# Convolution and rotary shuffle moved to VectorE, recurrence pieces in batches of four

## What was changed

The convolution becomes, per chunk of 512 columns, one multiply-and-add-constant and four multiply-adds on VectorE, issued in three portions (Ca, Cb, Cc). The rotary swap becomes a `stream_shuffle` on VectorE straight from PSUM, and the product with the sine table moves from VectorE to GpSimd, ahead of the sum there. The 14 recurrence pieces go in four batches (4, 4, 4, 2): one exponential of 128x2048 where the batch has one direction, squares two pieces at a time, one root of 128x2048. The squares of the attention output are summed in the instruction that makes them. The order lists of all engines are written anew; the last piece of the output projection lists, from unit 1085 on, is as before, and the output projection begins at unit 1052 instead of 1074.

```diff
-BATCHES = [(0, 1, 2), (3, 4, 5), (6, 7, 8), (9, 10, 11), (12, 13)]
+BATCHES = [(0, 1, 2, 3), (4, 5, 6, 7), (8, 9, 10, 11), (12, 13)]
...
-            def rope_swap(k, kind, h, g):
-                read_out(e, SWAP[kind], h, g)
-                mm(fbank(k), pmat, qb, True, True).then_inc(s_pe_fill, 1)
-            def lru_conv(k, j, c):
...
-                    for tp in range(5):
-                        x = mm(fbank(k), wD[:, tp, :], xl[:, c * 512 + tp:c * 512 + tp + 512], tp == 0, tp == 4)
...
+                e.stream_shuffle(rt2, fbank(k), [i ^ 16 for i in range(32)])
                 e.wait_ge(s_d_tab[r % 2], 16 * (r // 2 + 1))
                 e.tensor_tensor(rt1, fbank(k), tab[r % 2][:, 0, :], ALU.mult).then_inc(s_evac[FBANK[k]], 1)
-                e.tensor_tensor(rt2, fbank(k), tab[r % 2][:, 1, :], ALU.mult).then_inc(s_evac[FBANK[k]], 1)
...
             def rope_add(kind, h, g):            # GpSimd
+                e.tensor_tensor(rt2, rt2, tab[r % 2][:, 1, :], ALU.mult).then_inc(s_p_sin, 1)
                 e.tensor_tensor(dst, rt1, rt2, ALU.add).then_inc(s_p_rope, 1)
...
+            def decays(j, q):                    # ScalarE
+                batch = BATCHES[q]
+                for s in batch:
+                    read_out(e, "R", j, s)
+                runs = [batch] if len({DC[s][1] for s in batch}) == 1 else [(s,) for s in batch]
+                for run in runs:
+                    d = DC[run[0]][1]
+                    a = A4[:, PLACE[run[0]]:PLACE[run[-1]] + 1, :].rearrange("p a b -> p (a b)")
+                    x = act(a, a, AF.Exp, lcon[:, j, 4 + d:5 + d], lcon[:, j, 4 + d:5 + d])
+                x.then_inc(s_a_ex, 1)
             def roots(j, q):
+                for i in range(len(halves(q))):
+                    e.wait_ge(s_p_M, squares_done(j, q, i))
+                m = M4[:, 0:len(BATCHES[q]), :].rearrange("p a b -> p (a b)")
+                act(m, m, AF.Sqrt, -1.0, 1.0).then_inc(s_a_sq, 1)
...
+            def conv_taps(j, c, taps):           # VectorE
+                for tp in taps:
+                    if tp == 2:
+                        e.tensor_scalar(u, shifted(tp), lvec[:, j, tp:tp + 1], lvec[:, j, 5:6], ALU.mult, ALU.add).then_inc(s_v_uf, 1)
+                    else:
+                        e.wait_ge(s_v_uf, conv_ops(j, c) - 5 + TAPS.index(tp))
+                        e.scalar_tensor_tensor(u, shifted(tp), lvec[:, j, tp:tp + 1], u, ALU.mult, ALU.add).then_inc(s_v_uf, 1)
...
-                e.tensor_tensor(osq, o_j, o_j, ALU.mult).then_inc(s_v_osq, 1)
-                e.wait_ge(s_v_osq, n + 1)
-                e.tensor_reduce(ss_j, osq, AX.X, ALU.add).then_inc(s_v_ss, 1)
+                for i in range(4):
+                    x = e.scalar_tensor_tensor(osq[:, i, :], o_j[:, i, :], 1.0, o_j[:, i, :], ALU.mult, ALU.mult, accum_out=ss_j[:, i:i + 1])
+                x.then_inc(s_v_ss, 1)
```

More of the change, by code:

```diff
@@ L29 @@
 NDC = len(DC)
-NSET = 3
-BATCHES = [(0, 1, 2), (3, 4, 5), (6, 7, 8), (9, 10, 11), (12, 13)]
+BATCHES = [(0, 1, 2, 3), (4, 5, 6, 7), (8, 9, 10, 11), (12, 13)]
+NB = len(BATCHES)
+BATCH = {s: q for q, batch in enumerate(BATCHES) for s in batch}
+PLACE = {s: i for batch in BATCHES for i, s in enumerate(batch)}
+TAPS = [2, 0, 1, 3, 4]
 C_ORDER = [7, 6, 5, 4, 3, 2, 1, 0, 8]
@@ L34, with place_free, halves, squares_done @@
 PIECE = {cd: s for s, cd in enumerate(DC)}
+def place_free(j, s):
+    earlier = [NDC * jj + ss + 1 for jj in (j - 1, j) for ss in range(NDC) if jj >= 0 and PLACE[ss] == PLACE[s] and NDC * jj + ss < NDC * j + s]
+    return max(earlier, default=0)
+def halves(q):
+    return [BATCHES[q][i:i + 2] for i in range(0, len(BATCHES[q]), 2)]
+def squares_done(j, q, i):
+    per_block = sum(len(halves(b)) for b in range(NB))
+    return per_block * j + sum(len(halves(b)) for b in range(q)) + i + 1
 def unit(u):
@@ L63 @@
[L63 to L70, removed]
@@ new lines @@
+584 V4.5b I4.8a; 585 K4.6a; 587 V4.6b K4.7a; 588 MT3.4b; 590 V4.7a; 593 R4.9b; 596 I4.9a Q4.3b; 597 R4.10a; 600 I4.10b X5.7a;
+601 MT4.0b R4.11a; 603 G4.1b; 605 X5.6a; 606 I4.11b; 609 PK5.0a; 610 X5.5b PQ5.0a; 613 R4.12b; 616 I4.12a X5.4b; 618 R4.13a;
+621 I4.13b X5.3a; 623 X5.2a; 625 Q5.0b PT5.0a; 634 G4.2b MT4.1a; 638 R5.0b; 640 X5.1a; 644 LG4.1b; 647 I5.0a PT5.1b LG4.2a; 650 X5.0b;
+651 R5.1a; 653 LG4.3b; 656 I5.1a X5.8b LG4.4a; 658 Q5.1b; 659 R5.2a; 662 I5.2b; 665 G4.3a; 668 MT4.2b; 669 R5.3a; 672 I5.3b; 677 LG5.0a;
@@ new lines @@
+970 I7.9a; 973 R7.10b; 976 I7.10a; 979 R7.11b; 982 I7.11a; 987 Q7.2b; 989 G6.4a; 990 MT6.3b; 994 R7.12b; 997 LG7.1a; 1000 I7.12b;
+1003 LG7.2a CK7.0b; 1005 R7.13a K7.0b I7.13a; 1007 LG7.3b V7.0a; 1008 K7.1a; 1010 V7.1b K7.2a; 1013 V7.2b LG7.4a; 1014 K7.3b;
+1016 V7.3a K7.4b; 1017 G7.0a; 1019 V7.4b G7.1a; 1020 K7.5b; 1021 G7.2a; 1022 V7.5b; 1024 G7.3a K7.6b MT6.4a; 1027 G7.4b V7.6a;
+1028 K7.7b V7.7a; 1029 MT7.0b; 1035 Q7.3a; 1052 O0.0b; 1055 O0.1a; 1058 O1.0b; 1062 O1.1a; 1065 MT7.1b; 1066 O2.0a; 1069 O2.1b; 1072 O3.0a;
@@ new lines @@
+120 roots0.3; 122 G0.4; 126 LG0.2; 132 LG0.3; 135 LG0.4; 139 G1.0; 142 R1.0; 144 I1.0; 147 R1.1; 148 I1.1; 151 R1.2; 156 I1.2; 163 G1.1;
+166 R1.3 decays1.0; 168 I1.3; 171 roots1.0; 173 LG1.0; 176 R1.4; 179 I1.4; 181 R1.5; 183 I1.5; 195 R1.6; 197 I1.6; 199 G1.2;
+201 R1.7 decays1.1; 202 I1.7; 206 roots1.1; 211 R1.8; 213 I1.8; 216 R1.9; 219 I1.9; 220 R1.10; 222 I1.10; 224 R1.11; 225 decays1.2;
+226 I1.11; 229 G1.3 roots1.2; 235 R1.12; 238 I1.12; 241 R1.13; 243 decays1.3 I1.13; 246 LG1.1 roots1.3; 251 R2.0; 254 LG1.2; 259 LG1.3;
@@ new lines @@
+100 X1.2 gated0.11; 101 Ca1.7; 103 Cb1.7; 104 Cc1.7; 105 Ca1.6 Cb1.6 scan0.8; 106 Cc1.6; 107 scan0.9; 109 Ca1.5; 110 avs0.7 Cb1.5;
+112 gated0.12 Cc1.5; 113 finish0.7; 114 Q1.2; 115 squares0.3; 117 scan0.10 lru_out0.0; 118 X1.1; 119 apply0.3 gated0.13 scan0.11;
+122 LG0.1 MT0.3 Ca1.4 lru_out0.1 Cb1.4; 123 X1.0; 124 Cc1.4; 125 gate0.4 scan0.12 scan0.13; 127 avs0.8; 128 LG0.2 CK1.0;
+129 finish0.8 prompt_states0.0; 130 K1.0; 131 lru_out0.2 V1.0; 132 LG0.3; 133 K1.1; 134 lru_out0.3 V1.1; 135 LG0.4; 136 K1.2;
@@ new lines @@
+240 finish1.6; 242 Cc2.5 gated1.12; 243 scan1.10 lru_out1.0; 244 X2.1; 245 scan1.11 gated1.13; 246 Ca2.4; 248 LG1.1 Cb2.4;
+249 X2.0 Cc2.4 scan1.12; 250 lru_out1.1; 251 scan1.13; 253 prompt_states1.0; 256 avs1.7 LG1.2 finish1.7;
+259 lru_out1.2 squares1.3 LG1.3 apply1.3; 261 Q2.2; 262 MT1.3; 263 lru_out1.3; 267 LG1.4 lru_out1.4; 270 gate1.4; 271 gated2.0 X2.8;
+272 Ca2.3; 273 avs1.8; 274 CK2.0 Cb2.3; 275 finish1.8; 276 K2.0; 277 Cc2.3 gated2.1 Ca2.2; 279 V2.0 Cb2.2 gated2.2;
+280 K2.1 Cc2.2 Ca2.1 V2.1; 281 K2.2; 283 Cb2.1 Cc2.1 V2.2; 284 K2.3; 286 gate2.0 V2.3; 287 K2.4; 289 V2.4; 290 K2.5;
@@ new lines @@
+489 X4.3; 490 Ca4.5; 491 scan3.10; 492 Cb4.5; 493 PT4.1; 494 avs3.4 Cc4.5; 495 gated3.12 finish3.4; 496 scan3.11; 498 X4.2;
+499 gated3.13 lru_out3.0 Ca4.4 X4.1 Cb4.4; 501 scan3.12; 502 LG3.1 Cc4.4; 503 X4.0; 504 scan3.13; 506 lru_out3.1; 507 prompt_states3.0;
+512 avs3.5 LG3.2 finish3.5; 513 Q4.1; 515 squares3.2; 516 lru_out3.2; 519 gated4.0 apply3.2; 520 Ca4.3; 522 LG3.3 MT3.2 Cb4.3;
+523 lru_out3.3 Cc4.3; 525 gate3.3; 528 LG3.4 lru_out3.4 X4.8; 530 avs3.6 finish3.6; 532 gated4.1; 533 Ca4.2; 535 Cb4.2; 536 Cc4.2;
@@ new lines @@
+537 gated4.2; 538 Ca4.1; 539 Cb4.1; 541 Cc4.1; 545 gated4.3 Ca4.0; 546 Cb4.0; 548 avs3.7 Cc4.0 finish3.7 scan4.0;
+550 squares3.3 LG4.0 scan4.1; 553 Q4.2; 554 apply3.3; 555 scan4.2; 557 MT3.3 gated4.4; 558 scan4.3; 562 gate3.4; 565 gated4.5 avs3.8;
+566 CK4.0 finish3.8; 568 K4.0; 569 V4.0; 570 K4.1; 572 V4.1; 573 K4.2; 576 gated4.6 V4.2 K4.3; 578 gated4.7 gate4.0; 579 V4.3; 580 K4.4;
+581 scan4.4 V4.4; 582 K4.5; 584 scan4.5 avs3.9 V4.5; 585 gated4.8 avs4.0 Ca4.8; 586 K4.6 Cb4.8 finish3.9 Cc4.8 avs4.1 squares3.4;
@@ new lines @@
+637 MT4.1; 638 scan4.13; 640 avs4.4 prompt_states4.0 finish4.4; 642 X5.1; 643 lru_out4.0; 647 LG4.1 lru_out4.1 PT5.1 gated5.0; 648 Ca5.3;
+650 Cb5.3 LG4.2 Cc5.3; 651 X5.0; 652 lru_out4.2; 656 LG4.3 lru_out4.3 X5.8 gated5.1 Ca5.2; 658 avs4.5 Cb5.2; 659 LG4.4 Q5.1; 661 Cc5.2;
+662 finish4.5; 663 lru_out4.4; 664 squares4.2; 665 gated5.2 Ca5.1; 666 apply4.2; 668 gate4.3; 669 MT4.2 Cb5.1; 671 Cc5.1;
+676 avs4.6 finish4.6; 677 gated5.3 Ca5.0; 679 Cb5.0; 680 Cc5.0 scan5.0; 681 scan5.1; 683 LG5.0 scan5.2; 685 scan5.3; 689 gated5.4;
@@ new lines @@
+694 avs4.7 finish4.7; 695 gated5.5 squares4.3; 697 Q5.2; 699 apply4.3; 700 MT4.3; 703 gated5.6; 704 X6.7; 707 X6.6 gated5.7; 710 gate4.4;
+711 X6.5 scan5.4 avs4.8; 712 CK5.0 finish4.8; 713 scan5.5; 715 K5.0; 716 gated5.8 scan5.6 V5.0 Ca5.8; 718 K5.1 Cb5.8 V5.1 Cc5.8; 719 K5.2;
+720 scan5.7; 721 V5.2; 722 gated5.9; 723 K5.3; 724 gate5.0 V5.3; 725 gated5.10; 726 K5.4; 727 V5.4; 729 K5.5;
+730 avs4.9 gated5.11 finish4.9 V5.5; 731 avs5.0 K5.6; 732 avs5.1 Ca6.7; 733 X6.4 Cb6.7 squares4.4 V5.6; 734 K5.7; 736 Cc6.7 apply4.4 Ca6.6;
@@ new lines @@
+738 V5.7; 739 MT4.4 Cb6.6; 741 finish5.0; 743 Cc6.6 finish5.1; 744 Q5.3; 746 Ca6.5 squares5.0; 747 Cb6.5; 749 gate5.1 avs5.2 Cc6.5;
```

(96 more changed lines are left out.)

508 lines of the change are left out of this document (202 added, 306 removed).

## The program it belongs to

```python
h = rms_norm(x, g_pre) * (1.0 + scale) + shift
q, k, v, g_att, x_lru, g_lru = jnp.split(h @ w_in, SPLITS, axis=-1)
q, k = axial_rope(q), axial_rope(k)           # latent tokens only; halves of 32 lanes swapped at distance 16
o = diff_attention(q, k_all, v_all, lam)      # 8 heads, two softmax maps each; 512 cached + 4096 latent keys
att = (rms_norm(o, g_subln) * (1.0 - lam_init)) * silu(g_att)
u = conv_b + sum_j xp[:, j:j + T] * conv_w[j] # depthwise, width 4 (the kernel uses 5 shifted taps)
# per direction d:
r, i = sigmoid(u @ w_r[d] + b_r[d]), sigmoid(u @ w_i[d] + b_i[d])
a = exp(-8 * r * softplus(-lam_d))
hd = linear_scan(a, sqrt(1 - a * a) * (i * u), h0, reverse=(d == 1))
lru = (hf + hb) * silu(g_lru)
x_new = x + gate * rms_norm(concat([att, lru]) @ w_out, g_post)
```

## Baseline

| | |
|---|---|
| time, median of 3 | 2272.7 us |
| the profiled execution's own time | 2274.06 us |
| its span, slowest core | 2272.5 us |
| TensorE matmuls busy | 2070.0 us (91%) |
| ScalarE busy | 1613.5 us (71%) |
| VectorE busy | 1192.6 us (52%) |
| GpSimd busy | 609.1 us (27%) |
| chain that ended last | TensorE 75%, issue 6%, ScalarE 6%, VectorE 6%, DMA 3% |
| mean granted TensorE clock | 0.977 |

### One profiled run, no edit

The page is one execution under the profiler, slowest core; times in us unless marked ns, Lnnn a source line. Parts: engine busy times, 40 slices in busy tenths (PEclk is TensorE's granted clock), DMA queues, the critical chain, the costliest instruction groups (busy, mean ns, idle before and its releaser), DMA issues.

```text
span 2272.5 us, 59994 instructions; the slowest of 8 cores (2261.3 to 2272.5 us)
## 1 busy us (share of the span) xinstructions
PE 2070.0 (91%) x21400; PEld 1223.3 (54%) x21400; DVE 1192.6 (52%) x2130; ACT 1613.5 (71%) x1953; POOL 609.1 (27%) x618
## 2 busy tenths in 40 slices
PE   4668999999999999999999899999998999999996
PEld 1335555555556555655565455655564555654553
DVE  0464456574557554556557545764485455623232
ACT  2242789579985988688877888688975898564552
POOL 1212233232232232222233222332142213313222
PEclk9779999999999999999999999999999999999998
DMA  8952020320022211220123012220033001383331
GB/s 255 224 160 73 30 50 25 76 66 18 27 55 62 40 32 27 66 48 28 27 58 75 20 32 37 71 50 23 13 71 71 13 23 46 75 199 129 128 110 57
DMA packets 103555, 152.84 MB, mean 67 GB/s; under 512 B 39268, under 2 KB 76260, under 8 KB 103014
## 3 DMA queue, kind: packets, MB, share of 16 engines
q1 hardware_dynamic: 55192, 116.46, 16.0%
q0 software_dynamic: 48080, 32.54, 9.6%
HBM read 143.36 MB, written 25.58 MB: 74 GB/s over the span
## 4 chain that ended last, share of the span: by engine, by line
PE 75%; issue 6%; ACT 6%; DVE 6%; DMA 3%; POOL 1%; DVEq 0%; POOLq 0%; SPq 0%; ACTq 0%
PE ps_f L965 37%; PE ps_av L965 24%; PE ps_s L965 14%; ACT Et L1187 3%; DMA wa<-w_ada 2%; DMA xt<-xs 1%; ACT L1187 1%; DVE avs L1436 1%; DVE I L1532 1%; DVE att_b L1476 1%; ACT M L1187 1%; ACT A L1187 1%; PE ps_f L1101 0%; DVE rt L1383 0%; DVE rden L1449 0%
## 5 line engine op out<-in xcount | busy, mean ns | idle before, releaser
L1187 ACT ACTIVATE Et<-ps_s 128x1024 bf16<-128x1024 f32 x1168 | 1144.2, 1031 | 483.8 <-PE ps_s L965 477.8
L965 PE MATMUL ps_av<-vh,Et 128*128 128x129 bf16 x9216 | 727.4, 222 | 19.7 <-DVE avs L1436 17.9
L965 PEld LDWEIGHTS ps_av<-vh,Et 128*128 128x128 bf16 x9216 | 530.5, 98 | 265.0 <-issue 259.5
L965 PE MATMUL ps_s<-qT,kT 64*128 64x256 bf16 x4608 | 454.0, 275 | 58.6 <-ACT Et L1187 44.6
L965 PEld LDWEIGHTS ps_s<-qT,kT 64*128 64x128 bf16 x4608 | 136.2, 94 | 283.8 <-issue 209.8
L897 POOL TENSOR_TENSOR M<-A 128x512 f32<-128x512 f32 x112 | 127.6, 1139 | 363.8 <-ACT A L1187 359.7
L965 PE MATMUL ps_f<-hT,wq 128*128 128x512 bf16 x896 | 217.0, 387 | 6.0 <-DVEq L669 4.1
L965 PE MATMUL ps_f<-wq,hT 128*128 128x128 bf16 (+1 forms) x2304 | 158.6, 227 | 3.2 <-DVE vp L1415 1.8
L965 PEld LDWEIGHTS ps_f<-wq,hT 128*128 128x128 bf16 x2304 | 144.5, 99 | 15.5 <-issue 8.1
L863 POOL TENSOR_TENSOR kT<-rt,rt 128x512 bf16<-128x512 f32 x64 | 88.1, 1377 | 229.3 <-DVE rt L1388 213.2
L965 PE MATMUL ps_f<-wO,mt 128*128 128x512 bf16 x600 | 138.8, 384 | 0.5 <-DVE yt L1581 0.5
(11 more groups left out here) (151 smaller groups left out, 2530.3 us busy)
## 6 DMA issues: line engine op xcount, KB each, us to landing
tab<-rope SPq DMA_DIRECT2D x96, 512.0 KB, 3.6
xt<-xs SPq DMA_DIRECT2D x32, 512.0 KB, 12.2
wa<-w_ada POOLq DMA_DIRECT2D x8, 1536.0 KB, 11.0
xr<-xs SPq DMA_DIRECT2D x16, 512.0 KB, 4.6
y_s<-yt SPq DMA_DIRECT2D x16, 512.0 KB, 2.9
wq<-w_qkv POOLq DMA_DIRECT2D x8, 768.0 KB, 10.6
mix_d<-lru_b SPq DMA_DIRECT2D x40, 128.0 KB, 1.9
mt<-mix_d SPq DMA_DIRECT2D x5, 1024.0 KB, 7.8
```

The source lines that it names most:

```text
L965: return e.matmul(out, lhsT=lhsT, rhs=rhs, start=start, stop=stop, skip_group_check=skip)
L1187: return e.activation(out=out, in_=in_, func=func, scale=scale, bias=bias)
```

## Measured

Run time stayed within half a per cent, down by 0.28%.

| | before | after |
|---|---|---|
| time, median of 14 runs each | 2272.9 us | 2266.6 us |
| ratio of the times | | 0.9972, 95% interval 0.9964 to 0.9980 |
| span of the profiled core | 2272.5 us | 2269.1 us |
| TensorE matmuls busy | 2070.0 us | 2006.0 us |
| span less TensorE busy: its idle time | 202.5 us | 263.1 us |

The account below looks back on a forecast made before the run. The prediction took TensorE to bound the kernel, with ScalarE next. Some 115 us off TensorE less about 25 us of new waits made 90 us saved, so 2182 us, between 2145 and 2228 us.

Parts of the forecast that it names:

- What bounds the kernel: Whole kernel: TensorE bounds it where the change acts, matmuls busy 2070.0 of 2272.5 us; ScalarE next with 1613.5 us.
- TensorE's saving: Convolution and swap matmuls leave TensorE: 126 us of busy time, counted as some 115 us for overlap, leaving about 1955 us.
- The new waits: TensorE waiting for evacuations behind longer VectorE queues and for exponentials, above all around longer bursts: about 25 us charged.
- VectorE's work: Convolution on VectorE: 72 chunks of five operations near 0.75 us, 270 us; busy time up some 140 us to 1330.
- ScalarE's saving: Fewer batches save table loads, about 20 us; merged exponentials and roots save about 30 us; work falls to about 1565 us.
- The rival: VectorE holds up evacuations and rotated keys over 1.2 us in 96 rotary chunks and as many elsewhere: about 2290 us; slower 0.06.

## Afterwards

### Why the prediction was wrong

The prediction was 2182 us, from 2145 to 2228, with 0.91 for faster. The kernel got faster by 0.28%, 6.3 us, and not by 90. Two steps failed: the 25 us for all new waits, as idle time grew by 61 us, and the 115 us of busy time that TensorE was to lose, as it lost 64 us. On the profiled cores that is 36 + 51 = 87 us; the times miss by 84 us.

**The main cause is the work that the convolution puts in VectorE's queue.** Its four multiply-adds per chunk, 288 instructions, cost 54 us in the kernel after (0.9972 of the time before with them, 0.9736 without), of the 84 us between forecast and result. In the order lists of before they cost 107.5 us (the kernel before with the convolution moved alone took 1.0412 of the time before, and 0.9939 with these four left out). As TensorE's work the whole convolution was 89 us. How they cost it is plainest in that last pair, in which TensorE does the same matmuls: its waits that VectorE ended were 159 us with the four products and 90 us without, which is all of the 70 us by which its idle time differs, and the other 34 us are busy time, at a mean clock of 0.953 against 0.972. The steps, each a measured kernel:

| kernel | ratio | us | step |
|---|---|---|---|
| before | 1 | 2272.9 | |
| convolution off TensorE, one product of five on VectorE | 0.9939 | 2259.0 | -14 |
| all five products on VectorE | 1.0412 | 2366.5 | +107 |
| rotary swap as shuffle, sine product on GpSimd | 1.0429 | 2370.4 | +4 |
| batches of four, summed squares, new order lists: after | 0.9972 | 2266.5 | -104 |

The last step hides the loss. Which share of it the lists have, which the batches and which the summed squares, no run tells apart. In the second to fourth kernel the convolution's portions stand where a simple rule put them, so +107 holds for these places and +54 for the new lists.

**What bounds the kernel** (said: TensorE, with ScalarE next): right only in part. In the kernel after, 92 us of matmuls without use added 51 us, so TensorE's work was on the path at about 0.55 us per us. But in the order lists of before, taking its 89 us away, with VectorE at 1175.4 us and not loaded more than before, gained 14 us. TensorE then waits for exponentials, 73.7 us against 44.6 us. This is the second part of the miss: about 30 of the 84 us remain when the four products are gone. That exponentials or the fixed lists take them is argued from these waits; no run changes the exponentials alone.

**TensorE's saving** (said: 115 us, to 1955 us busy): it was busy 2006.0 us, 64 us less. The step left out was the clock. A mean clock of 0.977 over 2272.5 us is 2 x 0.023 x 2272.5 = 105 us at the lower of two levels; 0.954 over 2269.1 us is 209 us. Work in those 104 us more ran at half speed, which costs 52 us at most. An estimate of what it did cost comes from the two kernels with the same matmuls: 222 against 126 us at the lower level, and 34 us more busy, 0.35 us per us, which makes 37 us here. The other 14 of the 51 us were not there to be saved, as far as seen: with the convolution's matmuls alone removed and VectorE unloaded, 89 us of them took 64 us off the busy time, at 21 us more slow time, worth some 7 us. The removed matmuls would then have overlapped their neighbours by more than the 10 us that the prediction allowed; no run shows this by itself.

**The new waits** (said: VectorE sets no end, 25 us for all new waits): this step failed. TensorE's idle time rose from 202.5 to 263.1 us, by 61 us. Waits for exponentials grew by 25 us, those for the copy of the attention sums by 26 us (20.4 to 45.9), those for the scaled attention output by 16 us (11.1 to 27.5), while those for rotated keys fell by 12 us (12.9 to 1.3). VectorE was busy only 62% of the span: what mattered was how long an evacuation stood behind other work, once 6.52 us. A busy share says nothing of that.

**VectorE's work** (said: 270 us for the convolution, 1330 us in all): 304.5 us and 1411.6 us. The term was mis-sized because VectorE instructions that read SBUF take longer beside GpSimd (the last section): a multiply-add takes 749 ns with GpSimd still, as predicted, and 876 ns on average. Moving the sine product from GpSimd back to VectorE gave VectorE 72.7 us more to do and made it busy 14 us more; the time rose by 5 us, so the sine product's share of this hold is part of VectorE's load and not by itself the cause. The rest of the hold no run takes away.

**ScalarE's saving** (said: 50 us, to 1565 us): right in size, 1613.5 to 1565.3 us. Of the estimated 0.2 us for each start saved, the roots show 0.19 us (four of 619 ns against one of 1913 ns) and the exponentials 0.40 us (four of 829 ns against one of 2113 ns). What it was worth in time no run shows alone; TensorE waits for exponentials more than before.

**The rival** (said: VectorE holds up evacuations and rotated keys, about 2290 us): half of its mechanism was the right one and should have had a far larger chance. Evacuations were held up; waits for rotated keys fell in the kernel after. The convolution moved alone gave 2366.5 us. Its price was mis-added: over 1.2 us in 192 places is 230 us, and less 115 us saved that is about 2388 us and not 2290.

One undo did not fit a simple story. With the convolution back on TensorE in the new lists the kernel took 2336.8 us, 70 us over the kernel after. Taken at its word that makes the move worth 70 us in the new lists, where it costs 94 us in those of before. But the places of TensorE's convolution pieces in that kernel came from a simple rule, so the 70 us are no measure of the move. Perhaps each set of lists suits its own division of work; no run with lists tuned for the other division shows it.

### What to carry to other kernels

Before work is moved from the fullest engine to one that is 52% busy, ask what that engine does for the fullest one and how long that request may stand in its queue: in-order work of 0.75 us pieces, five to a chunk, turned longest waits of 2 us into ones of 6 us. Price idle gaps of TensorE twice, once as waiting and once as the lower clock after them: between two kernels with the same matmuls, 70 us more idle came with 34 us more busy. Don't take a group's busy time for what comes off when it goes: 89 us of matmuls took 64 us off TensorE. In a kernel that runs by fixed lists, measure the move alone in the old lists, with and without the new work, as new lists can hide its cost.
